# Softmax division in an attention block: in the probabilities' rows, or in the transposed output's gate

**Trace summary.** The page is one execution under the profiler, slowest core; times in us unless marked ns, Lnnn a source line. Parts: engine busy times, 40 slices in busy tenths (PEclk is TensorE's granted clock), DMA queues, the critical chain, the costliest instruction groups (busy, mean ns, idle before and its releaser), DMA issues.

```text
span 716.0 us, 11579 instructions
## 1 busy us (share of the span) xinstructions
PE 674.8 (94%) x4281; PEld 538.9 (75%) x4281; DVE 422.4 (59%) x991; ACT 333.2 (47%) x632; POOL 144.4 (20%) x95
## 2 busy tenths in 40 slices
PE   5999999999999999999998999999999999999993
PEld 4788887777778777777776787776888777777772
DVE  4857874396788477976698564553343354122247
ACT  5876653353335442534253434653563585112233
POOL 2021110111323022221124113300111156212101
PEclk9999999999999999999999999999999999999997
DMA  8521120111211131112111121101110416410005
GB/s 279 179 60 30 30 81 9 30 29 45 89 45 46 29 89 45 30 45 89 45 31 44 36 77 47 50 3 45 45 30 24 169 52 225 161 42 22 1 27 209
DMA packets 51863, 47.71 MB, mean 67 GB/s; under 512 B 5712, under 2 KB 44640, under 8 KB 51808
## 3 DMA queue, kind: packets, MB, share of 16 engines
q1 hardware_dynamic: 51808, 46.97, 21.5%
HBM read 39.62 MB, written 7.34 MB: 66 GB/s over the span
## 4 chain that ended last, share of the span: by engine, by line
PE 46%; DVE 13%; issue 3%; ACT 1%; DVEq 0%; ACTq 0%
PE j_ps L1471 13%; PE o_ps L1630 6%; PE pt_ps L1604 5%; PE s_ps L1680 5%; PE s_ps L1471 5%; PE s_ps L1533 4%; PE j_ps L1680 4%; DVE unread L1221 4%; DVE probT L1303 1%; PE s_ps L1686 1%; PE j_ps L1686 1%; DVE prob L1294 1%; DVE tk L1223 1%; PE pt_ps L1652 1%; DVE tk L1222 1%
## 5 line engine op out<-in xcount | busy, mean ns | idle before, releaser
L1471 PE MATMUL j_ps<-h_hi,w_hl 128*128 128x512 f32 (+2 forms) x656 | 213.1, 390 | 4.2 <-DVE h_lo L1080 2.3
L1471 PEld LDWEIGHTS j_ps<-h_hi,w_hl 128*128 128x128 f32 (+1 forms) x656 | 121.2, 186 | 30.0 <-issue 4.4
L713 POOL TENSOR_TENSOR w_hl<-w_raw,w_hl 128x1024 fp32r<-128x1024 f32 (+1 forms) x29 | 69.3, 2388 | 328.3 <-ACT w_hl L815 321.1
L998 ACT ACTIVATE prob<-prob,nmax 128x256 f32<-128x256 f32 (+7 forms) x128 | 90.0, 704 | 83.1 <-DVE nmax L1294 68.8
L1471 PE MATMUL j_ps<-h_lo,w_hl 128*128 128x512 f32 (+2 forms) x328 | 125.4, 382 | 0.0
L986 ACT ACTIVATE probT<-pt_ps 128x512 f32<-128x512 f32 (+3 forms) x88 | 41.2, 469 | 120.3 <-PE pt_ps L1604 119.7
L1604 PE MATMUL pt_ps<-ident,prob 128*128 128x128 f32 x496 | 73.2, 280 | 9.3 <-DVE gate L1321 5.1
L1604 PEld LDWEIGHTS pt_ps<-ident,prob 128*128 128x128 f32 x496 | 54.5, 140 | 26.8 <-issue 19.9
L1471 PE MATMUL s_ps<-h_hi,w_hl 128*128 128x512 f32 x224 | 73.8, 397 | 0.9 <-ACT qk L859 0.9
L1471 PEld LDWEIGHTS j_ps<-h_lo,w_hl 128*128 128x128 f32 (+1 forms) x328 | 61.1, 186 | 11.0
L1221 DVE TENSOR_SCALAR_CACHE_REDUCE unread<-idx,tk 128x384 uint8<-128x384 f32 (+5 forms) x72 | 67.8, 942 | 1.3
(11 more groups left out here) (246 smaller groups left out, 1066.8 us busy)
## 6 DMA issues: line engine op xcount, KB each, us to landing
w_raw<-in_w_in_dram SPq DMA_DIRECT2D x27, 512.0 KB, 3.9
idx<-in_x_dram SPq DMA_DIRECT2D x8, 512.0 KB, 6.3
bias<-in_a_tab_dram SPq DMA_DIRECT2D x8, 512.0 KB, 4.5
mixed_scratch<-gate SPq DMA_DIRECT2D x12, 256.0 KB, 2.4
bias<-in_x_dram SPq DMA_DIRECT2D x4, 512.0 KB, 6.5
probT<-in_w_mem_kv_dram SPq DMA_DIRECT2D x4, 512.0 KB, 6.6
bias<-in_w_out_dram SPq DMA_DIRECT2D x4, 512.0 KB, 4.2
out_dram<-idx SPq DMA_DIRECT2D x4, 512.0 KB, 3.3
```

What stands on the lines that cost most here:

```text
L713: pool.tensor_tensor(w_hl[:, w % 2, 1, :, 0:n], raw_of(w)[:, :, 0:n], w_hl[:, w % 2, 0, :, 0:n].bitcast(F32), ALU.subtract).then_inc(w_lo_ ...
L998: act.activation(prob[:, a, s % 2, 0:n], prob[:, a, s % 2, 0:n], ACT.Exp, scale=-1.0, bias=nmax[:, a, s % 2:s % 2 + 1], accum_out=lsum[:, ...
L1471: last = pe.matmul(bank[0:n, at:], a[:, k, 0:n], c[:, k, HALF * b + at:HALF * b + HALF], start=(k == 0 and q == 0), stop=(k == KD - 1 and ...
```

**Timings so far.**

| what | value |
|---|---|
| time, median of 3 runs | 719.12 us (717.1 to 721.47) |
| the profiled execution: its time, its span | 717.74 us, 716.0 us |
| TensorE (PE) busy | 674.8 us, 94% |
| VectorE (DVE) busy | 422.4 us, 59% |
| ScalarE (ACT) busy | 333.2 us, 47% |
| ScalarE busy, 460 to 560 us | 49.45 us of 100 |
| granted clock of the execution | 0.993 |

**Computes.**

```python
h = rms_norm(x, g_in)
qA, kA, vA, qB, kB, vB, qM, gate, qI, kI, wI = split(h @ w_in)      # T = 1024, D = 1024, heads of 64
oA = dilated_mixture_attention(qA, kA, vA, slopes_a)   # 8 heads, three windows, causal
oB = dsa_attention(qB, kB, vB, qI, kI, wI, slopes_b)   # 4 heads, top-256 keys of an indexer, causal
oM = memory_attention(qM, kM, vM)                      # 4 heads, 256 memory tokens
o = concatenate([oA, oB, oM]) * silu(gate)             # each softmax: p = exp(s - max), p / sum(p)
out = rms_norm(x + o @ w_out, g_final)
```

**Change tried.** Once a row's exponentials are summed, VectorE inverts that one column of sums, and ScalarE multiplies the row of probabilities by it in place; the transposes of the probabilities wait for that. The spread inverse sums (`linv`), their transposes and their multiplication into the gate are left out. On ScalarE the two new passes of a step stand after the exponentials and after `copy_probT` of the step before, ahead of the weight splits and the evacuation of the projection; on VectorE the two reciprocals stand after the first portions of the search and the last `copy_probT`.

```diff
+            def even_out(s, a):                                   # ScalarE
+                p, i = pair_of_step(s)
+                row = prob[:, a, s % 2, 0:P * key_tiles(s)]
+                act.wait_ge(inverse_ready, 2 * s + a + 1)
+                act.activation(row, row, ACT.Copy, scale=lsum[:, p % 2, i, a:a + 1]).then_inc(prob_even[a], 1)
...
                     if v_turn_of_step(s):
                         keep_values(*v_turn_of_step(s))
+                    even_out(s, 0)
+                    even_out(s, 1)
                     while next_w < min(coming(s) + 2, N_W):
...
-            def invert_sums(p, g):                                # VectorE
-                for a in range(2):
-                    dve.wait_ge(prob_ready[a], p * NT + 4 * g + 4)
-                inverse = lsum[:, p % 2, 4 * g:4 * g + 4, :]
-                link(dve.reciprocal(inverse, inverse))
-                dve.tensor_copy(linv[:, :, :, :], inverse.unsqueeze(3).broadcast_to([P, 4, 2, DH])).then_inc(linv_ready, 1)
-                groups[0] += 1
+            def invert_sum(s, a):
+                p, i = pair_of_step(s)
+                total = lsum[:, p % 2, i, a:a + 1]
+                dve.wait_ge(prob_ready[a], s + 1)
+                dve.reciprocal(total, total).then_inc(inverse_ready, 1)
...
             def finish_group(p, g):
-                dve.wait_ge(linv_turned, groups[0])
                 cut = slice(HALF * g, HALF * g + HALF)
-                dve.tensor_tensor(gates(p)[:, cut], pt_ps[0][:, :, :].rearrange("p a b -> p (a b)"),
-                                  gates(p)[:, cut], ALU.mult).then_inc(linv_used, 1)
-                dve.wait_ge(linv_used, groups[0])
                 dve.wait_ge(pv_done, CHUNK0[p * NT + 4 * g + 4])
                 dve.tensor_tensor(gates(p)[:, cut], o_ps[:, :], gates(p)[:, cut], ALU.mult).then_inc(og_ready, 1)
...
-                if s >= 1 and (s - 1) % 4 == 3:
-                    invert_sums(pair_of_step(s - 1)[0], (s - 1) % NT // 4)
                 choose_portions(s, 0)
...
                 if s >= 1 and len(chunks(s - 1)) == 2:
                     copy_probT(s - 1, 1)
+                if s < STEPS:
+                    invert_sum(s, 0)
+                    invert_sum(s, 1)
...
             def turn_prob(s, c):                                  # TensorE
                 g = CHUNK0[s] + c
                 for a in range(2):
-                    pe.wait_ge(prob_ready[a], s + 1)
+                    pe.wait_ge(prob_even[a], s + 1)
                     if g >= 1:
                         pe.wait_ge(pt_ready[a], g)
-                    if a == 0 and s // 4 >= 1:
-                        pe.wait_ge(linv_used, s // 4)
...
-            def turn_sums(s):
-                p, i = pair_of_step(s)
-                pe.wait_ge(linv_ready, s // 4 + 1)
-                pe.wait_ge(pt_ready[0], CHUNK0[s + 1])
-                for c in range(4):
-                    last = pe.transpose(pt_ps[0][:, c, :], linv[:, c, :, :].rearrange("p a f -> p (a f)"), ident[:, :])
-                last.then_inc(linv_turned, 1)
```

More of the change, by code:

```diff
@@ L343, in build_program @@
         lsum = sb("lsum", [P, 2, NT, 2])
-        linv = sb("linv", [P, 4, 2, DH])
         nmax = sb("nmax", [P, 2, 2])
@@ L445, in build_program @@
         pv_done = sem("pv_done")
-        linv_ready = sem("linv_ready")
-        linv_turned = sem("linv_turned")
-        linv_used = sem("linv_used")
+        inverse_ready = sem("inverse_ready")
+        prob_even = [sem("prob_even_a"), sem("prob_even_b")]
         og_ready = sem("og_ready")
@@ L1303, in copy_probT @@
                 dve.tensor_copy(probT[:, g % 2, 1, 0:n, :], pt_ps[1][:, 0:n, :]).then_inc(pt_ready[1], 1)
-            groups = [0]
-            def invert_sums(p, g):
-                for a in range(2):
-                    dve.wait_ge(prob_ready[a], p * NT + 4 * g + 4)
-                inverse = lsum[:, p % 2, 4 * g:4 * g + 4, :]
-                link(dve.reciprocal(inverse, inverse))
-                dve.tensor_copy(linv[:, :, :, :], inverse.unsqueeze(3).broadcast_to([P, 4, 2, DH])).then_inc(linv_ready, 1)
-                groups[0] += 1
+            def invert_sum(s, a):
[3 more added lines that the diff above has]
+                dve.reciprocal(total, total).then_inc(inverse_ready, 1)
             def finish_group(p, g):
                 dve.wait_ge(gate_ready, sum(w <= W_OF["gate", p] for (what, _), w in W_OF.items() if what == "gate"))
-                dve.wait_ge(linv_turned, groups[0])
                 cut = slice(HALF * g, HALF * g + HALF)
-                dve.tensor_tensor(gates(p)[:, cut], pt_ps[0][:, :, :].rearrange("p a b -> p (a b)"),
-                                  gates(p)[:, cut], ALU.mult).then_inc(linv_used, 1)
-                dve.wait_ge(linv_used, groups[0])
                 dve.wait_ge(pv_done, CHUNK0[p * NT + 4 * g + 4])
@@ L1638, in turn_values @@
                 pe.wait_ge(pt_ready[0], CHUNK0[s])
-                if s // 4 >= 1:
-                    pe.wait_ge(linv_used, s // 4)
                 n = P if PAIRS[p][0] == "A" else DH
@@ L1733, in _ @@
                     turn_values(s)
-                if s >= 1 and (s - 1) % 4 == 3:
-                    turn_sums(s - 1)
                 if early[2]:
```

**Predicted.** Where the change acts, TensorE was taken to bound the kernel. The sum was 719.1 - 14 + 8 = 713 us, taken as 714 us as ScalarE's passes also stand ahead of its evacuations; range 706 to 723 us.

**After the run.** Slower: a run takes 3.0% more time than it did.

The changed kernel takes 739.66 us (median of 4 runs, 739.48 to 742.78) against 718.98 us for the kernel before on the same chip: a ratio of 1.0296, 95% interval 1.0265 to 1.0327. It is slower by 20.7 us, and outside the range forecast.

A forecast was written before the change was run, and what follows sets the result against it.

The forecast's parts named there:

- TensorE bounds the kernel, and what is taken off it counts in full: On TensorE: 64 transposes removed, 9.4 us, and the wait for VectorE's gate multiplication, 4.7 us; at most 14 us gained.
- VectorE's work about cancels: On VectorE: 16 copies and 16 multiplications go, 128 tiny reciprocals come, which about cancels.
- A half or whole fill hides the passes, so only about ten steps stall: Half or all of a projection after a step's last transposes hides ScalarE's passes; around ten steps have half or none.
- 8 us for the steps with little or no fill: Late A pairs and B pairs: second head's transposes some 1 us late in around ten steps; 8 us with smaller steps.
- A pass takes 1.06 us at 1,024 keys: On ScalarE: each of 128 added passes takes some 1.06 us at 1,024 keys.
- The passes stand ahead of the evacuations: On ScalarE: the passes also stand ahead of its evacuations, so 714 us was taken in place of 713 us.
- The way to the other side: In all 24 wide steps passes delay transposes or evacuations about 1 us: 729 us; slower by over 0.5% had chance 0.20.

The follow-up runs named there:

- the kernel with the constant: The changed kernel with ScalarE's full-length passes multiplying by 0.5 and waiting for the exponentials alone, not VectorE's reciprocals: 724.17 us, ratio 1.0066.

**Why the prediction was wrong.**

**The main cause.** The change takes 16.7 us off the kernel and puts 36.9 us on. Without the new passes, and with all else changed, the kernel took 702.75 us; with them 739.66. The passes cost that much because of what they stand behind and ahead of in the engines' fixed lists: the reciprocal they need is behind the top-256 search on VectorE, and the passes themselves are behind a copy (of the values that TensorE transposes at a step's end) that waits for the end of TensorE's step, and ahead of the evacuation that TensorE needs for its next fill, the part of a later projection that it works on in between. With the reciprocals put ahead of the search and the passes ahead of that copy, all work kept, the kernel took 721.6 us: 18.1 us of the 36.9 us are these two places alone. (This kernel is called the one with both moves from here on.)

**TensorE bounds the kernel, and what is taken off it counts in full: right.** The prediction gave 14 us for 64 transposes and a wait for VectorE; without the passes the kernel was 16.7 us faster than before.

**VectorE's work about cancels: right in busy time, blind in order.** VectorE was busy 422.4 us before and 414.2 us after. But the 128 tiny reciprocals carry a wait for ScalarE and are waited for in turn: ScalarE stood 75.7 us waiting for them. Passes over a single column, which keep this handshake and take 287 ns each, still cost 16.0 us over no passes.

**A half or whole fill hides the passes, so only about ten steps stall: this is the step that failed.** It held ScalarE's spare time against the fill and did not follow the lists. Where VectorE runs the search it is late, and the fill is spent before the exponentials are out: at 189 us both rows were summed, VectorE first worked through two portions of the search, and TensorE's transposes waited 2.08 us. At the end of three pairs the passes pushed the evacuation back and the next fill waited 1.55 us instead of 0.28. Up to the step that starts at 461 us in the kernel before, the changed kernel lost 26.3 us against the one without passes, in steps for which the prediction had put down next to nothing.

**8 us for the steps with little or no fill: near in sum, in part by luck.** From the step at 461 us on, the passes cost 10.1 us, in the changed kernel and in the one with both moves alike. But the prediction counted about ten steps with 1 us each, late in the A pairs and in the B pairs. Five steps bear all of it, with 1.0 to 3.6 us each, and the steps between 483 and 582 us, most of the B pairs, lost 0.1 us. In the dearest, which starts at 477 us in the kernel before, the transposes waited 0.26 and 0.38 us for the two passes. What cost more was that ScalarE's evacuation, and behind it its copy of the transposed probabilities, came after the passes (1.14 us of wait), that VectorE's copy came late (1.32 us in the changed kernel, 0.86 with both moves), and that the clock fell.

**A pass takes 1.06 us at 1,024 keys: a little short.** It took 1.14 us, of which 94 ns are the scale that is read from a column of sums.

**The passes stand ahead of the evacuations: seen, and put at 1 us.** They do delay them, but for what stands ahead of the passes: moving the passes ahead of the copy that waits for TensorE's step, and leaving them ahead of the evacuations, gave 9.7 us (739.7 to 730.0 us). TensorE's waits for the evacuation, 4.6 us, were gone, its waits for the passes fell from 16.0 to 13.4 us, and the missing clock from 17.7 to 12.4 us (728.1 x 0.017). The prediction named the place behind, not the wait in front.

**The way to the other side, 1 us in each of 24 steps with more than four key tiles, 729 us: the direction, but not the mechanism.** The loss is lumpy: 4.3 us between two neighbouring steps at 189 to 197 us (two key tiles and one, not wide), 3.0 us from 325 to 336 us, and under 0.7 us in most wide steps.

**The clock was not in the sum.** A wait of 2 us cost more than 2 us where TensorE then worked at half clock for a while: the step with the wait of 2.08 us took 4.3 us longer than in the kernel before. Span times missing clock was 5.0 us before, 17.7 us in the changed kernel, 3.5 us without passes (701.6 x 0.005) and 8.6 us with both moves (717.8 x 0.012). By that, up to 14 us of the 36.9 us are the clock. Another count agrees: TensorE runs the same 4,217 matmuls with and without the passes, and is busy 680.9 us with them, 666.0 us without, 14.9 us more.

**What stays open.** With both moves the passes still cost 18.8 us over no passes, 16.2 us between the two profiled executions (spans 717.8 and 701.6 us). Of TensorE's own waits, those for the passes are 1.4 us; those for ScalarE's copies of transposed probabilities grew from 1.5 to 6.1 us and those for VectorE's from 7.7 to 13.3 us; and TensorE is busy 4.4 us longer (670.4 against 666.0 us). That is 16.0 us in all: what is left is mostly copies that come late and slower matmuls, not waits for the passes themselves. Why VectorE's copies come late was not tested; it now stands 33.9 us waiting for ScalarE's sums ahead of its reciprocals, 20.0 us without the passes. Whether ScalarE's copy ahead of the evacuation would win back more was not tried either.

**What to carry to other kernels.**

Work moved from the busiest engine to one with spare time is free only if its place in that engine's list is: look at what the instruction just ahead of it waits for, and at what waits for the instruction just behind it. Price a new handshake by the latest of the engines it passes through, in the stretch where that engine is late, not by the mean. Where stalls of TensorE are followed by half clock in the trace, put both in the sum, as a range: not every stall has a fall behind it.

**What the runs showed of the hardware.**

The groups of the pass at 1,024 columns, in the changed kernel (scale from a column of sums) and then in the kernel with the constant (busy us, mean ns | idle before):

```profile
L1006 ACT ACTIVATE prob<-prob,lsum 128x1024 f32<-128x1024 f32 x12 | 13.1, 1139 | 1.1 <-DVE lsum L1319 1.1
```

```profile
L1006 ACT ACTIVATE prob<-prob 128x1024 f32<-128x1024 f32 x12 | 12.0, 1045 | 0.0
```

A scale that is read per partition makes the instruction 94 ns longer, and 90 to 96 ns at each of the seven other widths, from 128 to 896 columns. The Trainium skill, ScalarE: Activation LUTs, What ACT_TABLE_LOAD costs, puts about 93 ns on each such operand; the trace agrees. The forecast of 1.06 us for a pass came from another instruction of ScalarE at 1,024 columns, a square of 1,060 ns, which has no such scale.

The clock fell after pauses that were not long, and not after each. In the changed kernel TensorE was busy for 1.43 us of the 4 us from 188 us on, and the next 4 us ran at 0.50. At the ends of two pairs it was busy for 2.15 us of 4, waiting 1.55 us for the same evacuation: from 340 us on the clock was at 0.60, from 260 us on at 1.00. Against the kernel without passes the step with the fall lost 3.0 us, the one without it 1.8 us.
